# Eighteen weight chunks converted from DRAM to DRAM ahead of their use, x and y rows on GpSimd's queue, group 1's gates moved

## The chip, the cores and the metric

The kernel runs on the 8 cores of one Trainium2 chip. The metric is the device time of the slowest core in microseconds. Each core computes one of the eight prompt sequences (4,096 tokens, width 1,024) and a share of the sample batch (16 of its 128 sequences, 8 new tokens each: one tile of 128 rows). No core waits for another.

## The reference

One decoder layer and a final norm, in float32. Everything has 1,024 columns unless said; the heads are four HGRN2 heads of 128 and eight attention heads of 64 over two key/value heads.

```
xn = rmsnorm(h)
zq, zf, zi, zg, sq, sk, sv = split(xn @ w_in)         # 4 x 512, 512, 128, 128
o_hg  = rmsnorm(recurrence(silu(zq), 1 - f, zi, log f)) * silu(zg)   # f = lb + (1-lb) sigmoid(zf)
o_swa = softmax attention over the last 128 tokens, with a sink logit per head
h = h + concat(o_hg, o_swa) @ w_out
h = h + square(relu(rmsnorm(h) @ w_up)) @ w_down      # 4,096 wide
y = rmsnorm(h)
```

Outputs are `y` of prompt and sample, the last recurrent state and the last 128 keys and values of both. The recurrence `S_t = diag(f_t) S_{t-1} + k_t v_t^T`, `o_t = S_t^T q_t` is computed in blocks.

## The kernel before, in words

**Tiles and groups.** A sequence is 32 tiles of 128 rows, in 8 groups of four. Work is an ordered list of tokens (`full_plan`), each with a planned time, and all five engines walk the same list and pick out what is theirs: TensorE the matmuls, ScalarE the evictions, activations and statistics, VectorE the elementwise work, SyncE (SP) most DMAs, GpSimd (POOL) casts. `period(p)` is the MLP of group p (tokens `up`, `dn`), with the recurrence and attention of group p+1 (`att_items`), its output projection (`out`) and the input projections of group p+2 (`zf zq zg sq sk zi`) with its gates (`ga gs ge gm`, one set for each of four heads: ScalarE and VectorE work that turns `zf` into decays). `prologue` holds the projections of groups 0 and 1, the attention of group 0 and its `out(0,j,nh)`. The sample tile's tokens begin with `m`; most of them lie in period 6. `mp(s)` is GpSimd's copy and decay of sample state s.

**Weights.** `wall` in DRAM holds 24 chunks of 128 x 4,096 float32 (2.10 MB): 0 to 5 input projection (5 is half size), 6 and 7 output projection, 8 to 15 up, 16 to 23 down. SBUF has a ring of six slots (`s_wr`) of one chunk in bfloat16 (1.05 MB). `with_loads` assigns each use in the plan a slot and a way of loading, in the order of use. A "cast" is a DMA on GpSimd's queue (q0) from `wall` to the slot, which converts on the way (L1555; L1552 for chunk 5). A "copy" is a DMA on SP's queue (q1) from `wbf`, a bfloat16 copy of the chunks in DRAM. `wbf` is filled by SP's stores from the slot (token `wst`, L1652; L1649 for chunk 5). A load waits until the last use of its slot is through. Chunks 0 to 7 are stored at their first use; the others at the use that the table `STORE_AT` names (0 to 3), until which they are cast again. That makes 40 casts, 24 stores and 146 copies. The first uses after the projections come in the order 6, 7, 8, 9, 16, 20, 10, 11, 17, 21, 12, 13, 18, 22, 14, 15, 19, 23.

```
        if cid in stored:
            kind.append(("copy", False))
        else:
            keep = cid < 8 or epoch >= STORE_AT[cid]
            kind.append(("cast", keep))
```

**Rows.** SP loads x rows (`xload`: a residual row tile into its place, `xstage`: an early copy for the statistics) 512 KB a tile, stores y rows when the last norm is done (`n3s`), and transposes normed rows by DMA (L1669, `n1t`, `n2t`). Statistics (`n1a`, ScalarE, L848) are the first thing that a group's projections need. SP takes its instructions in the order of the list; a wait there holds up all behind it. Two copies of the sample's caches go from DRAM to DRAM on SP in periods 3 and 4, 960 KB each.

**The end of the prologue.** `zg` of group 1 is planned at 107, 114, 116 and 118 (ScalarE applies `Silu`, L860), its gates at 99.5, 105, 110.5 and 115 (`Exp`, `Ln`). Attention tiles 0 to 3 of group 0 begin at 41, 61.5, 78.5 and 95.5.

Of the kernel before, what the change touches and what calls it, by code (L numbers as in the profile page):

```python
# [21 lines left out]
NXB = 2  # L22
EPS = 1e-6
NEG = -1.0e30
STORE_AT = {14: 0, 15: 0, 19: 0, 23: 0, 18: 0, 22: 0, 8: 1, 9: 1, 16: 1, 20: 1, 12: 1, 13: 1, 10: 2, 11: 2, 17: 3, 21: 3}


class Count:
# [38 lines left out]
def prologue(at):  # L67

    ev = [(at - 9, ("xload", 0, j)) for j in range(G)]
    for j in range(G):  # L70
        ev += [(at - 8 + j, ("n1a", 0, j)), (at - 8 + j + 0.2, ("n1s", 0, j)), (at - 8 + j + 1.5, ("n1b", 0, j))]
    ev.append((at - 3, ("lb",)))
    ev += [(at - 2, ("xload", 1, j)) for j in range(G)]

    def steps(kind, g, times):
        for i, o in enumerate(times):
            ev.append((at + o, (kind, g, i)))
            if kind == "zi":
                ev.append((at + o + 1.8, ("sv", g, i)))

    def row(first, n):
        return [first + STEP * i for i in range(n)]

    steps("zf", 0, row(0, 4))
    steps("zq", 0, row(8, 4))
    for j in range(G):
        o = at + 16.5 + 1.9 * j
        ev += [(o, ("n1a", 1, j)), (o + 1.6, ("n1s", 1, j)), (o + 4.5, ("n1b", 1, j))]
    steps("sq", 0, (19.5, 21.5, 23.5, 25.5))
    ev += gate_items(0, at + 24.5, 3.4, (0.0, 0.9, 2.2, 4.0))  # L90
    steps("sk", 0, (28.0,))
    steps("zi", 0, (31.5, 33.7, 35.9, 45.2))
    steps("zf", 1, row(38.3, 4))
    steps("zg", 0, row(50.9, 4))
    steps("zq", 1, row(57.8, 4))
    steps("sq", 1, (47.4, 49.1, 69.5, 72.0))
    steps("sk", 1, (74.0,))
    steps("zi", 1, (83.0, 86.0, 97.5, 100.0))
    for j, b in enumerate((41.0, 61.5, 78.5, 95.5)):
        late = {"ho": 58.6, "pv": 59.4} if j == 0 else {}  # L100
        ev += [(at + late.get(t[0], o), t) for o, t in att_items(0, j, b, ATT0)]
    for j, o in enumerate((78.0, 90.5, 103.0, 110.0)):
        o += at
        ev += [(o, ("out", 0, j, 0)), (o + 1.9, ("out", 0, j, 1)), (o + 4.5, ("n2a", 0, j)), (o + 6.4, ("n2s", 0, j)),
               (o + 9.6, ("n2b", 0, j))]
    for h, o in enumerate((99.5, 105.0, 110.5, 115.0)):
        ev += [(at + o + d, (k, 1, h)) for k, d in (("ga", 0.0), ("gs", 0.9), ("ge", 2.4), ("gm", 4.2))]
    steps("zg", 1, (107.0, 114.0, 116.0, 118.0))
    return ev, at + 121.0
# [110 lines left out]
def with_loads(plan):  # L220

    uses = []
    user = {}
    for i, t in enumerate(plan):
        key = use_of(t)
        if key is None:
            continue
        if key not in user:  # L230
            user[key] = len(uses)
            uses.append([key, i, i])
        uses[user[key]][2] = i
    kind = []
    stored = set()
    for (cid, epoch), a, z in uses:
        if cid in stored:
            kind.append(("copy", False))
        else:
            keep = cid < 8 or epoch >= STORE_AT[cid]  # L240
            kind.append(("cast", keep))
            if keep:
                stored.add(cid)
    ends = {}
    for u, (key, a, z) in enumerate(uses):
        ends.setdefault(z, []).append(u)
    starts = {a: u for u, (key, a, z) in enumerate(uses)}
    free = [(i, None) for i in range(NSLOT)]
    info = {}
    new = []  # L250
    nxt = 0
    keep_last = None
    late = []

    def load():
        nonlocal nxt
        while nxt < len(uses):
            epoch = uses[nxt][0][1]
            can = [f for f in free if not (f[0] == NSLOT - 1 and epoch >= NG - 2)]
            if not can:  # L260
                return
            free.remove(can[0])
            info[nxt] = (uses[nxt][0][0], can[0][0], can[0][1]) + kind[nxt]
            new.append(("wload", nxt))
            nxt += 1

    load()
    for i, t in enumerate(plan):
        new.append(t)
        if i in starts and info[starts[i]][4]:  # L270
            late.append(("wst", starts[i]))
        if t == ("zi", 0, 0) or t[0] not in ("zf", "zq", "sq", "sk") or t[1] > 1:
            if any(x == ("zi", 0, 0) for x in new):
                new += late
                late.clear()
        for u in ends.get(i, ()):
            free.append((info[u][1], u))
            if info[u][1] == NSLOT - 1:
                keep_last = plan[uses[u][2]]
        load()  # L280
    last = {u: plan[z] for u, (key, a, z) in enumerate(uses)}
    return new, info, user, last, keep_last

# [39 lines left out]
def build_program(known):  # L323
# [1168 lines left out]
    def pool_program(pool):  # L1492
# [41 lines left out]
        pool.affine_select(out=seqmask[:, :], in_=seqmask[:, :], pattern=[[8, 16]], base=7, channel_multiplier=-1, compare_op=ge,  # L1534
                           fill=0.0).then_inc(s("const"), 1)
        C.put("const", "const", 4)
        for t in plan:
            k = t[0]
            if k == "wload":
                u = t[1]  # L1540
                cid, slot, old, how, keep = winfo[u]
                if how == "cast":
                    if u == 0:
                        pool.wait_ge(*on(("stage", 0, 2)))
                    elif u == 2:
                        pool.wait_ge(*on(("stage", 1, 2)))
                    if old is not None:
                        pool.wait_ge(*full((wlast[old], "o")))
                        if winfo[old][4]:
                            pool.wait_ge(*on(("wst", old)))  # L1550
                    if cid == 5:
                        pool.dma_start(out=wring[slot][:, :, 0:256],  # L1552
                                       in_=wall_d[cid].rearrange("p (a b) -> p a b", a=8)[:, :, 0:256]).then_inc(s("wc%d" % slot), 16)
                    else:
                        pool.dma_start(out=WR[slot][:, :], in_=wall_d[cid]).then_inc(s("wc%d" % slot), 16)  # L1555
                    C.at(("wload", u), "wc%d" % slot, 16)
            elif k == "mcl":
                pool.wait_ge(*full((("sv", NG - 1, 3), "o")))
                for i in range(2):
# [24 lines left out]
    def sp_program(sp):  # L1584
# [5 lines left out]
                sp.dma_start(out=lnmix, in_=lnmix_d).then_inc(s("lnmix"), 16)  # L1590
        for dst, src in ((lbl, lbl_d), (hgn, hgn_d), (sinkb, sinkb_d), (sinkS, sinkS_d)):
            sp.dma_start(out=dst, in_=src).then_inc(s("cst"), 16)
        holder = {}
        finals = []
        for t in plan:
            k = t[0]
# [8 lines left out]
                sp.dma_start(out=dst[:, 0:120, :], in_=src[:, 8:128, :]).then_inc(s("kvc"), 16)  # L1605
            if k in ("xload", "xstage"):
                g, j = t[1:]
                if k == "xload" and g == 0:
                    continue
                if k == "xload" and g == SG:  # L1610
                    sp.wait_ge(*on("mgated"))
                    sp.dma_start(out=XS, in_=xs_d).then_inc(s("xS"), 16)
                    C.at(("x", SG, 0), "xS", 16)
                    continue
                first = k == "xload" and g == 1 and ("stage", 1, j) not in C.made
                i = stage_slot(g, j) if k == "xstage" else (g % 2) * 4 + j
                if i in holder:
                    sp.wait_ge(*on(holder[i]))
                if first and j == 0:
                    sp.wait_ge(*on(("wload", 0)))  # L1620
                src = xs_d if g == SG else x_d[(g * G + j) * 128:(g * G + j + 1) * 128, :]
                sp.dma_start(out=xres[i], in_=src).then_inc(s("x%d" % i), 16)
                if k == "xstage" or first:
                    C.at(("stage", g, j), "x%d" % i, 16)
                    holder[i] = ("gated", 1, 3) if first and i < 6 else ("normed", "n1", g, j)
                else:
                    C.at(("x", g, j), "x%d" % i, 16)
                    holder[i] = ("y", g, j)
            elif k == "wload":
                u = t[1]  # L1630
                cid, slot, old, how, keep = winfo[u]
# [77 lines left out]
                                 in_=st_d[sq + 3].rearrange("h d v -> d h v")).then_inc(s("s0%d" % i), 16)  # L1709
                    C.at(("s0", sq + 3), "s0%d" % i, 16)  # L1710
            elif k == "n3s":
                g, j = t[1:]
                sp.wait_ge(*on(("normed", "n3", g, j)))
                if g == SG:
                    sp.dma_start(out=ys_d, in_=XS).then_inc(s("yS"), 16)
                    C.at(("y", SG, 0), "yS", 16)
                else:
                    i = (g % 2) * 4 + j
                    sp.dma_start(out=y_d[(g * G + j) * 128:(g * G + j + 1) * 128, :], in_=xres[i]).then_inc(s("y%d" % i), 16)
                    C.at(("y", g, j), "y%d" % i, 16)  # L1720
                finals.append(("y", g, j))
            elif k == "spo":
                sp.wait_ge(*on(("S_bf", NG - 1, 3)))
                for h in range(4):
                    sp.dma_start(out=sp_d[h], in_=Sst[:, h * 128:(h + 1) * 128]).then_inc(s("spo"), 16)
# [78 lines left out]
```

## Time and profile before

| | us |
|---|---|
| median of 3 runs (lowest to highest) | 1636.78 (1636.58 to 1643.59) |
| the profiled execution | 1656.9 |
| its span, core 6, the slowest | 1655.9 |
| spans of the other seven cores | 1621.9 to 1643.0 |

| engine, core 6 | busy us | share |
|---|---|---|
| TensorE, matmul | 1514.6 | 91% |
| VectorE | 849.7 | 51% |
| ScalarE | 811.7 | 49% |
| GpSimd | 59.8 | 4% |
| q1 (SP's DMAs) | 251.08 MB | 48.6% of 16 engines |
| q0 (GpSimd's DMAs) | 42.47 MB | 16.4% of 16 engines |

The share is of the span of core 6. The 16 DMA engines serve both queues. A core's granted clock is TensorE's, 1.00 being full speed. The periods of core 6 begin at 189.2, 394.9, 601.2 and 780.4.

### The profile page before, as it was taken

How to read it: one execution, taken by the hardware profiler on the slowest of the kernel's cores; microseconds unless marked ns; L12 is line 12 of the kernel's file. 1: busy time of each engine (PE TensorE's matmuls, PEld its weight loads, DVE VectorE, ACT ScalarE, POOL GpSimd, SP SyncE). 2: the span in 40 equal slices, each digit the busy share in tenths (PEclk: the TensorE clock that was granted, in tenths of full speed). 3: DMA queues.
4: the chain of work that ended last, by engine and by line, in shares of the span. 5: the costliest groups of instructions: out<-in, count | busy, mean ns of one | idle time of the engine just before them, and what ended most of it. 6: DMA issues, size and time to landing. Idle time of an engine off the chain costs nothing.

```text
span 1655.9 us, 28057 instructions; the slowest of 8 cores (1621.9 to 1655.9 us)
## 1 busy us (share of the span) xinstructions
PE 1514.6 (91%) x8265; PEld 716.5 (43%) x8427; DVE 849.7 (51%) x1774; ACT 811.7 (49%) x1867; POOL 59.8 (4%) x107
## 2 busy tenths in 40 slices
PE   4776799999939999999999999999999987899997
PEld 2333344444414444444444444444444543444444
DVE  2646344436624375644655375437664375665223
ACT  4545744426425364545555356636554444453234
POOL 2000000000000000000000000000000021200000
PEclk9899788889969999999999999999999999999999
DMA  8953757889996668664885575574746368547321
GB/s 179 229 122 55 154 103 149 227 233 183 250 144 199 184 149 260 208 186 157 247 240 172 163 254 169 173 193 174 258 155 187 108 150 272 173 147 229 130 107 65
DMA packets 131793, 295.36 MB, mean 178 GB/s; under 512 B 67616, under 2 KB 93216, under 8 KB 105760
## 3 DMA queue, kind: packets, MB, share of 16 engines
q1 hardware_dynamic: 120832, 251.08, 48.6%
q0 software_dynamic: 10816, 42.47, 16.4%
q8 instruction: 76, 1.25, 0.3%
q14 instruction: 69, 0.57, 0.1%
HBM read 275.13 MB, written 48.63 MB: 196 GB/s over the span
## 4 chain that ended last, share of the span: by engine, by line
PE 76%; DMA 9%; ACT 6%; issue 4%; DVE 4%; SPq 1%; ACTq 0%; DVEq 0%; POOL 0%; POOLq 0%; another core or an unknown queue 0%
PE pb L582 35%; PE pb L718 23%; PE pb L589 10%; DMA s_wr<-wall 4%; DMA wbf<-s_wr 2%; ACT s_rl L998 1%; PE pb L598 1%; DMA s_xres<-x 1%; ACT s_Pr L957 1%; PE pb L699 1%; PE pb L651 1%; PE pb L685 1%; ACT s_junk L848 1%; PE pb L835 1%; DMA y<-s_xres 1%
## 5 line engine op out<-in xcount | busy, mean ns | idle before, releaser
L582 PE MATMUL pb<-s_hnT,s_wr 128*128 128x512 bf16 x1991 | 477.2, 391 | 32.7 <-DMA s_wr<-wall 25.2
L718 PE MATMUL pb<-s_wr,s_aT 128*128 128x512 bf16 x1991 | 471.6, 386 | 16.7 <-ACT s_aT L1004 12.9
L1121 DVE TENSOR_TENSOR s_xres<-pb,s_xres 128x512 f32<-128x512 f32 x320 | 219.2, 689 | 303.8 <-PE pb L718 214.6
L582 PEld LDWEIGHTS pb<-s_hnT,s_wr 128*128 128x128 bf16 x2048 | 198.2, 100 | 269.6 <-issue 80.5
L718 PEld LDWEIGHTS pb<-s_wr,s_aT 128*128 128x128 bf16 x2048 | 197.0, 99 | 258.9 <-issue 70.8
L998 ACT ACTIVATE s_rl<-pb 128x512 bf16<-128x512 f32 x256 | 152.4, 595 | 209.2 <-PE pb L582 202.4
L582 PE MATMUL pb<-s_XN,s_wr 128*128 128x512 bf16 x931 | 211.4, 385 | 12.8 <-DMA s_wr<-wall 11.5
L1004 ACT ACTIVATE s_aT<-s_rl 128x512 bf16<-128x512 bf16 x256 | 161.2, 630 | 27.0 <-ACT s_rl L998 2.4
L582 PEld LDWEIGHTS pb<-s_XN,s_wr 128*128 128x128 bf16 x952 | 93.7, 99 | 125.5 <-issue 18.9
L589 PE MATMUL pb<-s_wr,s_omT 128*128 128x512 bf16 x500 | 119.0, 398 | 5.7 <-ACT s_omT L987 4.7
L957 ACT ACTIVATE s_Pr<-pb,s_mneg 128x128 bf16<-128x128 f32 x256 | 90.2, 365 | 57.2 <-DVE s_mneg L1262 57.2
L848 ACT ACTIVATE s_junk<-s_xres 128x1024 bf16<-128x1024 f32 x69 | 72.6, 1053 | 73.9 <-DVE s_xres L1121 65.9
L860 ACT ACTIVATE s_U<-pb 128x512 bf16<-128x512 f32 (+1 forms) x100 | 59.4, 596 | 79.9 <-PE pb L582 62.2
L1189 DVE CAST s_U<-pb 128x512 bf16<-128x512 f32 x32 | 22.0, 687 | 145.1 <-PE pb L582 144.5
L589 PEld LDWEIGHTS pb<-s_wr,s_omT 128*128 128x128 bf16 x512 | 51.5, 101 | 70.7 <-issue 21.8
L1113 DVE SCALAR_TENSOR_TENSOR s_xnb<-s_xres,s_rs,s_lnmix 128x1024 bf16<-128x1024 f32 x33 | 42.3, 1281 | 54.0 <-ACT s_rs L854 45.2
L589 PE MATMUL pb<-s_wr,s_XN 128*128 128x512 bf16 (+2 forms) x440 | 64.0, 302 | 4.0 <-ACT s_U L860 1.9
L1244 DVE COPY_PREDICATED pb<-s_before,pb 128x256 f32<-128x256 uint16 x124 | 46.9, 423 | 39.0 <-PE pb L651 39.0
L987 ACT CAST s_omT<-pb 128x512 bf16<-128x512 f32 x32 | 18.6, 582 | 92.6 <-PE pb L699 92.6
L1316 DVE TENSOR_TENSOR s_PT<-pb,s_wprev 128x1024 bf16<-128x1024 bf16 x31 | 21.2, 685 | 78.7 <-PE pb L685 78.7
L860 ACT ACT_TABLE_LOAD x13 | 16.7, 1283 | 88.0 <-PE pb L582 87.9
L957 ACT ACTIVATION_READ_ACCUMULATOR s_Pr<-pb,s_mneg 128x1 f32 x256 | 52.3, 204 | 0.0
(217 smaller groups left out, 1379.4 us busy)
## 6 DMA issues: line engine op xcount, KB each, us to landing
s_wr<-wbf SPq DMA_DIRECT2D x140, 1024.0 KB, 5.8
s_wr<-wall POOLq DMA_DIRECT2D x39, 1024.0 KB, 11.2
s_xres<-x SPq DMA_DIRECT2D x60, 512.0 KB, 6.9
wbf<-s_wr SPq DMA_DIRECT2D x23, 1024.0 KB, 11.7
y<-s_xres SPq DMA_DIRECT2D x32, 512.0 KB, 6.7
s_SGR<-st SPq DMA_DIRECT2D x16, 256.0 KB, 4.4
ss<-s_SGR SPq DMA_DIRECT2D x16, 256.0 KB, 3.2
s_wr<-wbf SPq DMA_DIRECT2D x6, 512.0 KB, 4.5
```

The lines of the kernel that those rows point to most:

```text
L582: m = pe.matmul(PB[b][:, :], lhsT=W[:, k, col:col + 128], rhs=rhs[:, k, :], start=(k == 0), stop=(k == 7))
L589: m = pe.matmul(PB[b][:, 0:c1 - c0], lhsT=lhs[:, k, j * 128:(j + 1) * 128], rhs=W[:, k, c0:c1], start=(k == 0), stop=(k == 7))
L718: m = pe.matmul(PB[b][:, :], lhsT=aT[:, f, j * 128:(j + 1) * 128], rhs=W[:, f, :], start=(f == 0), stop=(f == 7))
L848: act.activation(out=junk[:, :], in_=xs_[:, :], func=AF.Square, accum_out=ssq[i][:, 0:1]).then_inc(s("ssq"), 1)
L860: act.activation(out=dst, in_=PB[b][:, cols], func=func, scale=scale).then_inc(s("free%d" % b), 1)
L957: m = act.activation(out=Pr[j % 2][:, hd, :], in_=PB[b][:, gg * 256 + 128:(gg + 1) * 256], func=AF.Exp, scale=0.125, bias=mneg[:, hd:hd + ...
L998: act.activation(out=r[:, :], in_=PB[b][:, :], func=AF.Relu).then_inc(s("free%d" % b), 1)
L1004: act.activation(out=aT[:, i, :], in_=r[:, :], func=AF.Square).then_inc(s("aT"), 1)
L1113: dve.scalar_tensor_tensor(out=xnb[r % NXB][:, :], in0=xs_[:, :], scalar=rs[norm_no[key] % NSTAT][:, 0:1], in1=ln[:, :], op0=ALU.mult, op1 ...
L1121: dve.tensor_tensor(out=h, in0=PB[b][:, :], in1=h, op=ALU.add).then_inc(s("free%d" % b), 1)
L1189: dve.tensor_copy(out=qsT[g % 2][:, h, :], in_=PB[b][:, :]).then_inc(s("free%d" % b), 1)
L1244: m = dve.copy_predicated(out=sc[:, :, 128:256], mask=before[:, :].bitcast(U16).unsqueeze(1).broadcast_to([128, 2, 128]), data=sc[:, :, 0: ...
```

## The change

- `STORE_AT` goes. Only the six input projection chunks are cast into slots and stored as before.
- The other eighteen are converted by one DMA each on GpSimd's queue from `wall` to `wbf`, both in DRAM (token `conv`), one behind the other in order of first use, right behind the last of the six casts. Each has a semaphore. All slot loads of these chunks are copies by SP, which wait for it.
- x rows (from the staged rows of group 2 on, the sample's too) and y rows are issued by GpSimd instead of SP. x rows of groups 0 and 1 stay on SP. `holder` names what must be over before a row's place is filled again.
- The gates of group 1 are planned at 74, 80, 86 and 92 instead of 99.5, 105, 110.5 and 115, between attention tiles 1 and 2.

```diff
-    for h, o in enumerate((99.5, 105.0, 110.5, 115.0)):
+    for h, o in enumerate((74.0, 80.0, 86.0, 92.0)):
...
-    stored = set()
+    stored = set(range(NPROJ, NCH))
     for (cid, epoch), a, z in uses:
         if cid in stored:
             kind.append(("copy", False))
         else:
-            keep = cid < 8 or epoch >= STORE_AT[cid]
-            kind.append(("cast", keep))
-            if keep:
-                stored.add(cid)
+            kind.append(("cast", True))
+            stored.add(cid)
...
+    turn = sorted(range(NPROJ, NCH), key=lambda cid: first_use[cid])
+    at = max(i for i, t in enumerate(new) if t[0] == "wload" and info[t[1]][3] == "cast")
+    new[at + 1:at + 1] = [("conv", cid) for cid in turn]
...
+        holder = {i: ("y", 0, i) if i < 4 else ("gated", 1, 3) if i < 6 else ("normed", "n1", 1, i - 4) for i in range(8)}
...
+            elif k == "conv":
+                pool.dma_start(out=wbf_d[t[1]], in_=wall_d[t[1]]).then_inc(s("conv%d" % t[1]), 16)
+                C.at(("stored", t[1]), "conv%d" % t[1], 16)
+            elif k in ("xload", "xstage"):
+                g, j = t[1:]
+                if k == "xload" and (g == 0 or g == 1 and not staged):
+                    continue
+                staged = True
...
+                pool.wait_ge(*on(holder[i]))
+                src = xs_d if g == SG else x_d[(g * G + j) * 128:(g * G + j + 1) * 128, :]
+                pool.dma_start(out=xres[i], in_=src).then_inc(s("p%d" % i), 16)
...
+            elif k == "n3s":
+                g, j = t[1:]
+                pool.wait_ge(*on(("normed", "n3", g, j)))
...
+                    pool.dma_start(out=y_d[(g * G + j) * 128:(g * G + j + 1) * 128, :], in_=xres[i]).then_inc(s("y%d" % i), 16)
```

SP's code for the same rows is removed, but for the first rows of group 1.

## Rows read from the trace of the kernel before

**Rows 1.** Page, busy tenths of core 6 in 40 slices of 41.4 us.

```profile
PE   4776799999939999999999999999999987899997
...
DMA  8953757889996668664885575574746368547321
```

**Rows 2.** Windows of core 6: length, engines busy us (count), clock, DMA share, GB/s.

```profile
189.00:395.00 206.00, 203.70 (x923) 89.02 (x942) 90.07 (x193) 94.95 (x218) 7.41 (x14) 0.85 0.79 183
395.00:601.00 206.00, 177.32 (x928) 82.31 (x945) 100.25 (x208) 94.31 (x222) 3.18 (x6) 0.93 0.85 186
601.00:780.00 179.00, 174.90 (x921) 81.45 (x938) 100.36 (x208) 94.01 (x221) 2.12 (x4) 1.00 0.68 197
...
189.00:330.00 141.00, 139.09 (x627) 59.75 (x640) 62.73 (x155) 70.33 (x172) 5.29 (x10) 0.81 0.75 168
```

**Rows 3.** Core 3's first two groups, same columns; spans and clocks of two cores.

```profile
190.00:391.00 201.00, 179.30 (x933) 81.93 (x934) 89.58 (x193) 93.95 (x217) 7.41 (x14) 0.95 0.84 188
391.00:584.00 193.00, 178.85 (x960) 82.74 (x958) 100.27 (x209) 95.40 (x225) 3.35 (x7) 0.97 0.84 199
...
core 0: 1643.0 us, clock 0.971
...
core 3: 1640.3 us, clock 0.974
```

**Rows 4.** Timeline: start, us, engine, line, op, out<-in, idle before <-releaser.

```profile
455.25 0.53 POOL L1555 DMA_DIRECT2D s_wr<-wall  x1 [14.96 <-DMA wbf<-s_wr]
...
493.61 1.91 PE L582 MATMUL pb<-s_hnT,s_wr 128*128 128x512 bf16 x4 [25.19 <-DMA s_wr<-wall]
```

**Rows 5.** Line 1669, the transposes: landing in 440 to 480, in 800 to 1120.

```profile
DMA to landing us min/median/max: 35.2/38.9/42.5
...
DMA to landing us min/median/max: 3.0/4.0/7.4
```

**Rows 6.** Timeline of GpSimd; landing of its casts of 30 to 60.

```profile
36.77 1.08 POOL L1555 DMA_DIRECT2D s_wr<-wall  x2
80.70 0.53 POOL L1555 DMA_DIRECT2D s_wr<-wall  x1 [42.85 <-PE pb L582]
...
DMA to landing us min/median/max: 11.0/20.7/26.2
```

**Rows 7.** Timeline of SyncE: the first three stores.

```profile
57.92 1.60 SPq L1652 DMA_DIRECT2D wbf<-s_wr  x3
```

**Rows 8.** Timeline of TensorE: `out(0,0,0)` and the first `up`.

```profile
118.90 1.89 PE L589 MATMUL pb<-s_wr,s_omT 128*128 128x512 bf16 x8
...
189.20 1.01 PE L582 MATMUL pb<-s_hnT,s_wr 128*128 128x512 bf16 x2 [3.40 <-ACT s_hnT L875]
```

**Rows 9.** Timeline of ScalarE, first and last of seven table loads.

```profile
162.76 1.28 ACT L860 ACT_TABLE_LOAD   x1 [3.92 <-PE pb L582]
...
186.05 1.28 ACT L860 ACT_TABLE_LOAD   x1
```

**Rows 10.** Timeline of TensorE in the sample tile.

```profile
1388.87 0.25 PE L756 MATMUL pb<-s_U,s_wr 128*128 128x8 bf16 x4 [7.39 <-POOL s_wr L1574]
```

**Rows 11.** DMA of 400 to 409: queue: packets, MB, share of 16 engines.

```profile
q0 software_dynamic: 205, 1.43, 103.1%
```

**Rows 12.** DMA of 65 to 77.

```profile
q1 hardware_dynamic: 1582, 4.49, 103.4%
```

**Rows 13.** DMA of 416 to 426.

```profile
q0 software_dynamic: 176, 1.31, 82.4%
q1 hardware_dynamic: 177, 0.66, 17.4%
```

**Rows 14.** DMA of core 2 from 1008.5 to 1012.9.

```profile
DMA packets 103, 1.43 MB, mean 326 GB/s; under 512 B 32, under 2 KB 32, under 8 KB 32
...
q1 hardware_dynamic: 103, 1.43, 76.2%
```

**Rows 15.** Timeline of ScalarE, first statistics of group 2.

```profile
245.58 1.04 ACT L848 ACTIVATE s_junk<-s_xres 128x1024 bf16<-128x1024 f32 x1
```

More of the change, by code:

```diff
@@ L24 @@
 NEG = -1.0e30
-STORE_AT = {14: 0, 15: 0, 19: 0, 23: 0, 18: 0, 22: 0, 8: 1, 9: 1, 16: 1, 20: 1, 12: 1, 13: 1, 10: 2, 11: 2, 17: 3, 21: 3}
+NPROJ = 6
 class Count:
@@ L280, in with_loads @@
         load()
+    first_use = {}
+    for (cid, epoch), a, z in uses:
+        first_use.setdefault(cid, a)
+    turn = sorted(range(NPROJ, NCH), key=lambda cid: first_use[cid])
+    at = max(i for i, t in enumerate(new) if t[0] == "wload" and info[t[1]][3] == "cast")
+    new[at + 1:at + 1] = [("conv", cid) for cid in turn]
     last = {u: plan[z] for u, (key, a, z) in enumerate(uses)}
@@ L1536, in pool_program @@
         C.put("const", "const", 4)
+        holder = {i: ("y", 0, i) if i < 4 else ("gated", 1, 3) if i < 6 else ("normed", "n1", 1, i - 4) for i in range(8)}
+        staged = False
         for t in plan:
@@ L1556, in pool_program @@
                     C.at(("wload", u), "wc%d" % slot, 16)
+            elif k == "conv":
[6 more added lines that the diff above has]
+                staged = True
+                if k == "xload" and g == SG:
+                    pool.wait_ge(*on("mgated"))
+                    pool.dma_start(out=XS, in_=xs_d).then_inc(s("xS"), 16)
+                    C.at(("x", SG, 0), "xS", 16)
+                    continue
+                i = stage_slot(g, j) if k == "xstage" else (g % 2) * 4 + j
+                pool.wait_ge(*on(holder[i]))
+                src = xs_d if g == SG else x_d[(g * G + j) * 128:(g * G + j + 1) * 128, :]
+                pool.dma_start(out=xres[i], in_=src).then_inc(s("p%d" % i), 16)
+                if k == "xstage":
+                    C.at(("stage", g, j), "p%d" % i, 16)
+                    holder[i] = ("normed", "n1", g, j)
+                else:
+                    C.at(("x", g, j), "p%d" % i, 16)
+                    holder[i] = ("y", g, j)
+            elif k == "n3s":
+                g, j = t[1:]
+                pool.wait_ge(*on(("normed", "n3", g, j)))
+                if g == SG:
+                    pool.dma_start(out=ys_d, in_=XS).then_inc(s("yS"), 16)
+                    C.at(("y", SG, 0), "yS", 16)
+                else:
+                    i = (g % 2) * 4 + j
+                    pool.dma_start(out=y_d[(g * G + j) * 128:(g * G + j + 1) * 128, :], in_=xres[i]).then_inc(s("y%d" % i), 16)
+                    C.at(("y", g, j), "y%d" % i, 16)
             elif k == "mcl":
@@ L1592, in sp_program @@
             sp.dma_start(out=dst, in_=src).then_inc(s("cst"), 16)
-        holder = {}
         finals = []
@@ L1607, in sp_program @@
                 g, j = t[1:]
[L1608 to L1628, printed above, removed]
+                if k == "xload" and g == 1 and ("stage", 1, j) not in C.made:
+                    if j == 0:
+                        sp.wait_ge(*on(("wload", 0)))
+                    sp.dma_start(out=xres[4 + j], in_=x_d[(G + j) * 128:(G + j + 1) * 128, :]).then_inc(s("x%d" % (4 + j)), 16)
+                    C.at(("stage", 1, j), "x%d" % (4 + j), 16)
             elif k == "wload":
@@ L1711, in sp_program @@
             elif k == "n3s":
[L1712 to L1721, printed above, removed]
+                finals.append(("y",) + t[1:])
             elif k == "spo":
```

## The prediction

> **What bounds the kernel now.** I read the page first. TensorE is busy nine tenths or more in nearly every slice from the fifth on, except around slice 11, where the DMA engines are full [rows 1]. So beyond the prologue a change pays only where TensorE waits. The windows by group show how much that is. On core 6 the first two MLP groups take 206 us each and the third 179, with equal work in all three [rows 2]: 27 us are lost in each of the first two. They are not the same loss. In the first TensorE is busy for 203.7 us of it: its clock was granted at 0.81 of full speed up to 330 [rows 2], so it was slow and didn't wait. In the second it was busy for 177 of 206, so it waited. On core 3, whose clock is at 0.95 and more, the two groups lose 22 and 14 us, both by waiting [rows 3]. The other seven cores end by 1643.0 [rows 3], near the median of the runs (1636.8), so core 6's slow clock is a thing of this execution, and I go by core 3. The timeline of core 6 names the waits. A cast chunk issued at 455.3 is waited for by TensorE for 25.2 us, until 493.6 [rows 4]. Transposes beside casts take 35 to 43 us from issue to landing, those after the last cast 3.0 to 7.4 [rows 5]. What is lost is lost where GpSimd's casts meet SP's transposes, and a kernel without casts after the prologue would not have it.
>
> In the prologue the order is: four casts issued up to 37.8 us, the last 26.2 us after its issue, so at 63.5 [rows 6]; SP's stores of the projection chunks from 57.9 on [rows 7]; `out(0,0,0)`, which needs chunk 6, at 118.9; the first `up` at 189.2 [rows 8].
>
> **What goes.** Of 40 cast loads 34 go, the 18 first uses and 16 repeats, and the 18 stores of those chunks. The casts beside transposes are gone, so I take away the whole 36 us of core 3. If the loss were not the casts' (the bound on the other side) nothing would come back; equal work at 179 us in the third group speaks against that. Core 3: span 1640.3 and 1.0 around it (the profiled execution took 1656.9, its span 1655.9), less 36, is 1605.3. Core 6, with both of its 27 us away, comes to 1656.9 - 54 = 1602.9; with the slow clock left, to 1630.
>
> **Gates.** `ga` to `gm` of group 1 move from among `zg(1,*)` to the stretch after attention tile 1. In the tail ScalarE loads a table seven times from 162.8 to 186.1, at 1.28 us, as `Silu` of `zg` alternates with `Exp` and `Ln` [rows 9]. With the gates away five are left: -2.6. The gates' own work on ScalarE (four Activates and copies each, some 2 us, for three heads) leaves the tail too; part of it comes back as DVE work between tiles 1 and 3. I take -8 us and bounds of -12 and +4.
>
> **Sample tile.** GpSimd now waits for normed rows and for y stores before `mp(1)`. TensorE already stands 7.39 us for `mp(4)` in that stretch [rows 10]. The new wait may take the place of that one (0) or come on top (+7); I take +2. Other x and y rows are 8 packets per DMA engine each and hidden by their lead of half a group: 0. Sum so far: 1605.3 - 8 + 2 = 1599.3.
>
> **The eighteen conversions.** They stand right behind the last prologue cast, and GpSimd waits for nothing between them. At about 0.53 us each [rows 6] all are queued before 50 us, while in the kernel before the casts came one by one as slots fell free. Each reads 2.10 MB and writes 1.05 MB. Such a transfer isn't in the trace, so I bound it. Below: a cast to SBUF alone runs at 1.43 MB in 9 us [rows 11], 6.6 us for a chunk, if the write to DRAM costs nothing more. Above: read and write add up; stores alone move 4.49 MB in 12 us [rows 12], 2.8 us a chunk, so 9.4. Between the two I take 8.0. All together: 18 x 8.0 = 144 us (119 to 169), from 63.5 on.
>
> The Trainium skill (HBM Reference, Specifications) gives a core about 358 GB/s of its pair's bandwidth: an estimate by it would be 3.15 MB / 358 = 8.8 us and 158 us in all. The trace's own two rates, 318 GB/s of reads and 374 of writes, lie on either side.
>
> That load by itself would be hidden. What isn't is the queue behind it on SP. Where both queues have work they take turns packet by packet: between 416 and 426 us q0 moved 176 packets and q1 177, though a q0 packet is a row of 8 KB of cast output and a q1 packet one of 4 KB [rows 13]. How long a conversion's packets are the trace doesn't show. Both its ends are contiguous, and the one DRAM-to-DRAM copy there is (960 KB) was merged: 71 large packets made 1.43 MB, which 55 of 8 KB and 16 of 60 KB give [rows 14]. So I take long ones, 16 or 32 per chunk, one or two per engine.
>
> Now count SP's packets per engine from 63.5 on, in order. Store 0, just issued [rows 7], has about half of its 8 left, stores 1, 2 and 4 have 8 each, and the store of chunk 5 has 64 of 512 bytes (half the columns, so 1,024 row pieces; SP issues it behind the first three). Then the copy of chunk 6, 8, which before was a cast issued at 80.7 [rows 6] and is now last in that line; store 5, 8; the copy of chunk 7, 8. That is 116 packets. Each that meets a conversion waits for one packet of it. Long packets: 18 to 36 per engine are all there are, so SP gets 18 to 36 turns in 144 us and the rest when the conversions are over. They end at 63.5 + 144 + 6 = 213.5; the some 89 packets left, half of them tiny, take 15 more: chunk 7 lands at 228. `out(0,0,1)` wanted it 4 us after 118.9. The stall is 228 - 123 = 105 us. With 6.6 us a conversion it is 80, with 9.4 it is 131.
>
> **The rule beside it.** The Trainium skill (DMA: Bandwidth & Descriptors, Queues, rings and completion order) says that each DMA engine goes round robin over the queues with work, by packet. The counts 176 and 177 agree. It speaks against this change as the counts do, and by it the result would be the same.
>
> What the stall hides: nothing else is waiting for it, since GpSimd's x rows for group 2 come behind the conversions at about 215, and group 2's statistics are themselves put off by the stall. Later chunks are then all converted, and a copy takes half of what a cast took. TensorE restarts at a low clock as after 493.6, a few us, in the bounds.
>
> **The sum.** 1599.3 + 105 = 1704.3, say 1704. Its own bounds: 1679 and 1730. The profiled execution before was 20 us above the median of its runs because of core 6's clock and jams; the sum holds neither, so it stands against the median of 1636.8 as it is: 1.04.
>
> **Rivals.**
> - *Short packets* (128 rows of 8 KB, as a cast to SBUF has). Each of SP's 116 waits for one eighth of a conversion, 1.0 us, and takes 0.06 to 0.31 itself: 116 x 1.0 + 22 = 138, chunk 7 at 201, stall 78 us, 1677 (6.6 and 9.4 us a conversion: 1658 and 1698). For it: a cast's rows; against it: the merged copy.
> - *The conversions run beside everything else* (the other side). SP's packets don't queue behind them, because a DRAM-to-DRAM packet doesn't hold its engine as a cast's does, or because the six stores are through by 80 as now. Chunk 6 needs conversion 1 alone, done by 73; the last is done by 213, before group 0's end, and each in its turn. No stall: 1599; with x rows of group 2 some us late, up to 1620. For it: the 4.4 us in which that one DRAM-to-DRAM copy passed had the engines busy for 76% of it [rows 14], 3.4 us. It decides if SP's stores land before 100 us.
> - *x rows on GpSimd's queue jam the transposes as casts did.* A transpose would take 7.4 us, the worst of [rows 5], instead of 4.0: with no slack 3 us in each of six groups, +18 on top of 1599: 1617. Against it: the rows are short and not cast.
> - *Bandwidth alone binds.* The 116 packets slip by, but group 2's x rows come behind everything: 57 MB of conversions and some 15 MB of stores and copies from 63.5 on, at 374 GB/s [rows 12] or 318 (2.86 MB read in 9 us [rows 11]), end at 256 to 290. ScalarE's statistics of group 2, now at 245.6 [rows 15], come 10 to 44 us late: 1609 to 1643.
>
> **Chances.** Long packets with the stall 0.42, short packets 0.20, bandwidth alone 0.10, beside everything 0.20, x rows jam 0.08. Predicted: 1704. Leaving out no more than 2 in 10 means reaching to the case without a stall, with the gates at their -12: 1595 to 1730; the likeliest one alone: 1679 to 1730. Under 1628.6 (faster by over 0.5%, which is about what a measurement here tells from no change) lie the last two and half of bandwidth alone: 0.33. Within 0.5%, to 1645: its other half, 0.05. Slower: 0.62.
>
> **What would show it.** Right: in the profile after, conversions queued by 50 us, TensorE idle from about 119 or 123 until after 200, waiting for a DMA `s_wr<-wbf`; SP's store of chunk 5 landing over 50 us after its issue; groups 0 and 1 after the stall at 179 to 182 us each. Conversions ending at 182 to 233 size the 8.0. The first `up` would come some 8 us earlier than 189.2 plus the stall. Wrong: stores landed by 90 us, `out(0,0,0)` on time, and the total near 1600; or TensorE stopped behind ScalarE's statistics of group 2, which is the bandwidth case. If groups 0 and 1 still took over 190 us each without casts, the loss was not theirs.

## The result, and the profile after

The changed kernel takes 1749.53 us (median of 4 runs, 1746.45 to 1794.4) against 1640.18 us before, measured beside it. The ratio is 1.0652, 95% interval 1.0592 to 1.0712: slower by 6.5%. The forecast was 1704 and a range up to 1730. That it would lose, and where, was forecast; how much was not. (In some runs the cores of one half of the chip get a lower clock and the time is longer; the ratios here leave such runs out, the medians don't.)

The page of the profiled execution (1746.45 us, core 6), the rows that answer to [rows 1], with the granted clock in tenths:

```profile
span 1745.4 us, 28201 instructions; the slowest of 8 cores (1733.4 to 1745.4 us)
...
PE   4850016799999999999999999999989998899997
...
PEclk9985558999999999999999999999999999999999
DMA  8999992345647454746475647564855558557431
```

TensorE does nothing in slices 4 and 5, and the DMA engines are full from slice 2 to 6. Before, that stretch was the second half of the prologue. The windows of core 6 (columns as in [rows 2]): the stall, the rest of the prologue, groups 0 and 1, and the period that begins with group 5.

```profile
118.00:254.00 136.00, 0.00 (x0) 0.00 (x0) 1.66 (x2) 2.24 (x5) 0.00 (x0) 0.52 0.99 141
254.00:324.20 70.20, 47.52 (x275) 23.28 (x276) 40.53 (x92) 38.20 (x89) 2.15 (x4) 0.82 0.37 132
324.20:505.80 181.60, 177.86 (x940) 81.94 (x941) 89.38 (x193) 94.23 (x218) 2.12 (x4) 0.99 0.47 151
505.80:684.80 179.00, 176.38 (x952) 81.89 (x950) 100.20 (x208) 94.23 (x222) 6.38 (x12) 1.00 0.57 186
1221.90:1419.70 197.80, 188.93 (x1104) 91.82 (x1101) 102.37 (x211) 100.72 (x238) 7.82 (x14) 0.98 0.57 173
```

Groups 0 and 1 took 206 us each in [rows 2]; now 181.6 and 179.0. The conversions' place in time is in GpSimd's timeline, with their times from issue to landing, and what they did to SP in SP's (columns as in [rows 4]), with the landing of the one copy issued between 180 and 200:

```profile
36.93 5.41 POOL L1564 DMA_DIRECT2D wbf<-wall  x11
...
50.58 1.96 POOL L1564 DMA_DIRECT2D wbf<-wall  x4 [3.20 <-issue]
...
DMA to landing us min/median/max: 37.9/122.1/193.7
```

```profile
57.44 1.78 SPq L1674 DMA_DIRECT2D wbf<-s_wr  x3
59.31 0.65 SPq L1671 DMA_DIRECT2D wbf<-s_wr  x1
60.05 122.33 SPq L1674 DMA_DIRECT2D wbf<-s_wr  x1
182.58 23.44 SPq L1664 DMA_DIRECT2D s_wr<-wbf  x1
...
s_wr<-wbf SPq DMA_DIRECT2D x1, 1024.0 KB, 71.3
```

```profile
254.07 3.57 PE L593 MATMUL pb<-s_wr,s_omT 128*128 128x512 bf16 x8 [136.47 <-DMA s_wr<-wbf]
```

All eighteen were queued by 52.5 and the last landed at 245.7. The last store of those first five needed 122 us only to be issued, the copy of chunk 6 was issued at 182.6 and landed at 253.9, and `out(0,0,0)` waited 136.5 us for it. Between 120 and 180 the two queues moved (packets, MB, share of 16 engines; answers to [rows 13]):

```profile
q0 software_dynamic: 275, 5.87, 89.6%
q1 hardware_dynamic: 276, 2.02, 8.2%
```

They took turns one to one. The conversions' packets were 32 KB each, 32 per chunk and two per engine; 5.87 MB are 179 of them, and q0's other records are marks of 4 bytes. Each held its engine for 60 x 16 x 0.896 / 179 = 4.8 us; the median of single ones was 4.72 to 4.78 on the eight cores. Over the whole stretch from 63.5 to 245.7 SP's packets held an engine for 7.2% of 182.2 us, 13 us:

```profile
q1 hardware_dynamic: 1657, 4.71, 7.2%
```

The difference by stages, from the start of each stage's first matmul:

| us | core 6 | core 3 | forecast (core 3) |
|---|---|---|---|
| `out(0,0,0)` later | +135.2 | +131.3 | +105 |
| from there to the first `up` | -0.2 | -1.6 | -8 |
| groups 0 and 1 | -51.4 | -32.4 | -36 |
| periods 5 and 6 (sample tile) | +8.4 - 2.8 | +6.5 - 2.9 | +2 |
| all, with +0.5 and less elsewhere | +89.5 | +100.9 | +63 |

The spans say the same: 1655.9 to 1745.4 and 1640.3 to 1741.2.

### The profile page after: what moved, and what is told of

Its sections match the earlier page's. It is cut to its first block, busy times and chain, and to the rows that moved or that the text cites. A ratio compares the mean times of both kernels' runs of the same rounds, so it can differ in the third digit from the quotient of the medians.

```text
span 1745.4 us, 28201 instructions; the slowest of 8 cores (1733.4 to 1745.4 us)
## 1 busy us (share of the span) xinstructions
PE 1501.0 (86%) x8427; PEld 709.9 (41%) x8427; DVE 848.4 (49%) x1774; ACT 807.5 (46%) x1865; POOL 95.8 (5%) x177
## 4 chain that ended last, share of the span: by engine, by line
PE 74%; another core or an unknown queue 8%; ACT 6%; DMA 5%; issue 4%; DVE 3%; ACTq 0%; POOL 0%; SPq 0%; DVEq 0%; POOLq 0%
PE pb L586 33%; PE pb L722 23%; PE pb L593 10%; DMA s_xres<-x 2%; ACT s_Pr L961 2%; ACT s_rl L1002 2%; DMA s_wr<-wall 1%; PE pb L602 1%; PE pb L703 1%; PE pb L655 1%; DMA y<-s_xres 1%; PE pb L689 1%; ACT s_junk L852 1%; PE pb L839 1%
## 5 line engine op out<-in xcount | busy, mean ns | idle before, releaser
L586 PE MATMUL pb<-s_hnT,s_wr 128*128 128x512 bf16 x2048 | 468.6, 382 | 8.8 <-ACT s_rl L1002 4.8
L586 PEld LDWEIGHTS pb<-s_hnT,s_wr 128*128 128x128 bf16 x2048 | 194.7, 98 | 240.1 <-issue 25.5
L593 PE MATMUL pb<-s_wr,s_omT 128*128 128x512 bf16 x512 | 116.7, 389 | 138.8 <-DMA s_wr<-wbf 136.5
L947 ACT COPY s_kt_tok<-pb 128x512 bf16<-128x512 bf16 x32 | 18.6, 581 | 194.8 <-PE pb L640 194.8
L1579 POOL DMA_DIRECT2D s_xres<-x x52 | 27.6, 532 | 841.5 <-DVE s_xnb L1117 569.0
```

Source lines behind the costliest of these rows:

```text
L586: m = pe.matmul(PB[b][:, :], lhsT=W[:, k, col:col + 128], rhs=rhs[:, k, :], start=(k == 0), stop=(k == 7))
L593: m = pe.matmul(PB[b][:, 0:c1 - c0], lhsT=lhs[:, k, j * 128:(j + 1) * 128], rhs=W[:, k, c0:c1], start=(k == 0), stop=(k == 7))
L1579: pool.dma_start(out=xres[i], in_=src).then_inc(s("p%d" % i), 16)
```

## The experiments

**Half of the conversions ahead (e2).** Changed kernel; GpSimd issues the other nine when chunk 7's copy has landed.

```diff
             elif k == "conv":
+                if t[1] == 21:
+                    pool.wait_ge(*on(("wload", wuser[(7, -1)])))
```

> Nine conversions as in the changed kernel; GpSimd issues the other nine only when the first copy of chunk 7 has landed. Theory of turns (18 packets of 32 KB per DMA engine instead of 36, each 4.75 us plus 0.3 for SP's packet): the first nine end at 63.5 + 18 x 5.05 = 154, chunk 6 lands at about 165, so the stall before out(0,0,0) is 45 to 52 us instead of 136.5. The other nine then take some 90 us more and delay the copies of group 0 one by one, which gives part of it back. Rival, bandwidth alone (the stall is as long as all bytes ahead of chunk 6 take at the rate of the whole): SP's own 5.5 MB are all that is ahead, and the stall was not made by the number of conversions; it would stay above 100 us.

Measured: 1677.7 us (one run). `out(0,0,0)` began at 161.6 to 169.4 on the eight cores. Core 2, TensorE's waits:

```profile
PE pb L593 <- DMA s_wr<-wbf: 50.0, 1, 50.0
```

The conversions queued ahead set the stall: 36 packets per engine give 136 us, 18 give 50, as expected (45 to 52). The rival of above 100 us falls. Whether their number or their bytes count, this run doesn't tell; e3 and e9 change the packets and leave the bytes. The other nine cost some 14 us again in group 0 (195.5 us instead of 182).

**Short pieces (e3).** Changed kernel; pieces of 2 KB.

```diff
-                pool.dma_start(out=wbf_d[t[1]], in_=wall_d[t[1]]).then_inc(...)
+                for half in range(2):
+                    rows = slice(half * 64, half * 64 + 64)
+                    pool.dma_start(out=wbf_d[t[1]][rows, :].rearrange("p (a b) -> a p b", a=4),
+                                   in_=wall_d[t[1]][rows, :].rearrange("p (a b) -> a p b", a=4)).then_inc(...)
```

> Each conversion is two DMAs over 64 rows, written in pieces of 1,024 elements (2 KB of output) in an order that can't be merged into long packets. Theory of turns: SP's packets wait for a packet of 2 KB (0.3 us by the changed kernel's 4.75 us for 32 KB) instead of 32 KB; 116 of them take 116 x 0.6 = 70 us at most, chunk 7 lands by about 135, the stall is under 20 us, and the total is between 1600 and 1630. Rival, bandwidth alone: the size of a packet changes nothing, chunk 6 still lands at about 250 and the total stays at 1740 to 1750. Third: short pieces cost more per byte, the conversions last 300 us or more, and the stall moves into group 0: 1650 to 1740.

Measured: ratio 1.2028 (1.1983 to 1.2072). `out(0,0,0)` was on time (118.3 on core 6) and `out(0,0,1)` 14 us late at 136.7, so SP did get through between short packets, and the first theory's stall of under 20 us came about. But group 0 took 525 to 530 us. GpSimd's timeline, and the queues between 200 and 230:

```profile
131.48 0.85 POOL L1566 DMA_DIRECT2D wbf<-wall  x1 [13.19 <-issue]
146.61 0.84 POOL L1566 DMA_DIRECT2D wbf<-wall  x1 [14.28 <-issue]
```

```profile
q0 software_dynamic: 2093, 1.08, 22.0%
```

The engines stood 78% idle of q0's work; each half chunk was issued some 14 us after the last, GpSimd idle in between for nothing that the profile shows. So the 16 engines are not the limit here; that it lies on GpSimd's side of the queue is what is left, and no run shows where. The total is the third theory's outcome, with another cause than it named, and worse than its figure.

**Row packets (e9).** Changed kernel; 128 packets of 8 KB per chunk.

```diff
-                pool.dma_start(out=wbf_d[t[1]], in_=wall_d[t[1]])
+                pool.dma_start(out=wbf_d[t[1]].rearrange("(a p) e -> p a e", a=2),
+                               in_=wall_d[t[1]].rearrange("(a p) e -> p a e", a=2))
```

> The changed kernel with each conversion written in rows of 8 KB that can't be merged (128 packets per chunk, 8 per DMA engine, instead of 32 of 32 KB). A packet of 2 KB took 0.17 us and one of 32 KB 4.75, so one of 8 KB takes between 0.69 and 1.19 us. Theory of turns: SP's 116 packets per engine wait for one each, 116 x (0.69 to 1.19 + 0.3) = 115 to 173 us from 63.5 on, so chunk 7 lands at 180 to 236, the stall is 57 to 113 us instead of 136 and the total 1667 to 1723. Rival, bytes alone decide: packets of another size change neither the rate nor the order, the stall stays within 5 us of 136.

Measured: 1722.8 us in the profiled execution. Core 6, TensorE's waits, and q0 between 120 and 180:

```profile
PE pb L593 <- DMA s_wr<-wbf: 106.6, 2, 88.1
...
q0 software_dynamic: 876, 6.39, 95.4%
```

107 us in two waits instead of 136 in one, at the high end of what was expected, since an 8 KB packet held its engine for 1.17 us (6.39 MB are 780 of them, and 60 x 16 x 0.954 / 780 = 1.17). Same bytes, other packets, another stall: this was the forecast's rival "short packets". Its 78 us went by 1.0 us a packet; with 1.17 its sum gives 116 x 1.17 + 22 = 158 and a stall of 98.

**Conversions paced (e7), and in rows (e10).** x and y rows back on SP; the first two conversions at once, each later one when an earlier chunk's copy has landed. e10 adds e9's edit.

```diff
             elif k == "conv":
+                ahead = {8: (6, -1), 9: (7, -1), 16: (8, 0), 17: (9, 0), 21: (16, 0), 12: (20, 0), ...}
+                if t[1] in ahead:
+                    pool.wait_ge(*on(("wload", wuser[ahead[t[1]]])))
```

> Rows on SP, gates early, and all eighteen conversions, but paced: the first two right behind the casts, each later one only when an earlier chunk's copy has landed (three to five uses ahead of its own). Theory of turns: 4 packets of 32 KB per engine stand between SP and chunk 6, 20 us, so SP is through by 105 and there is no stall at out(0,0,0); a copy still meets up to two packets of 4.75 us for each conversion in the queue, so group 0 may lose 5 to 20 us: total 1600 to 1625. Rival (conversions cost too much wherever they stand, 182 us of full DMA engines beside group 0's copies and group 2's transposes): group 0 takes 210 us or more, total 1630 to 1650.

> The paced kernel (rows on SP, gates early) with each conversion in rows of 8 KB (8 packets per engine and conversion, 1.1 us each, instead of 2 of 4.75). Theory of turns: a copy of 8 packets waits at most 8 x 1.1 us beside conversions instead of 8 x 4.75, so the copies of group 0 land in 10 to 15 us instead of 40 to 55; a transpose of 64 packets waits for all conversion packets in either case. The conversions last as long in all. Group 0 gains 5 to 15 us of its 27: total 1615 to 1627. Rival, the sum of DMA work decides group 0: it stays at 203 to 210 us, total 1628 to 1634.

Measured: e7 1631.1 us, ratio 0.9961 (0.9930 to 0.9992); e10 1636.9 us, 0.9954 (0.9932 to 0.9975). The first five stores had landed by 98 and chunk 6 by 100.5 (core 5 of e7) and `out(0,0,0)` was on time, at 113.0 to 118.0. But group 0 took 200.6 to 210.3 us in e7 and 208 to 213 in e10, group 1 179. Core 5 of e7, GpSimd's first wait for chunk 6, then groups 0 and 1:

```profile
100.96 0.50 POOL L1566 DMA_DIRECT2D wbf<-wall  x1 [62.53 <-DMA s_wr<-wbf]
...
188.80:399.10 210.30, 182.42 (x939) 83.28 (x940) 89.51 (x193) 94.58 (x218) 3.96 (x8) 0.93 0.90 197
399.10:578.20 179.10, 176.38 (x953) 81.95 (x951) 100.23 (x208) 94.53 (x222) 0.00 (x0) 1.00 0.55 186
```

No stall, so pacing does what the theory of turns says of the prologue. On group 0 and the total (1631, not 1600 to 1625) e7's rival is nearer. The expectation that e10's short packets would free group 0 fell: with the packets cut to a quarter, group 0 took no less. With the DMA engines 90% busy in it, I read that as the sum of the work deciding there; no run takes the work away and keeps all else. There are no casts in either group 0, so its loss is not one of casts alone.

**Stores at the first use (e8).** Kernel before; no conversions, no repeated casts, gates early.

```diff
-STORE_AT = {14: 0, 15: 0, 19: 0, 23: 0, 18: 0, 22: 0, 8: 1, ...}
+STORE_AT = {cid: 0 for cid in range(8, 24)}
```

> The kernel before with two edits: every chunk is stored at its first use (no repeated casts, 18 stores in group 0), gates early. No conversions. If what group 1 lost before (14 to 27 us) was made by repeated casts, group 1 takes 179 us; group 0 keeps its loss or loses more by the stores (190 to 215 us). Total 1620 to 1630. Rival: the stores in group 0 jam it by as much as group 1 gains, total 1635 to 1645.

Measured: ratio 0.9970 (0.9939 to 1.0002). Core 6, groups 0 and 1:

```profile
188.20:394.20 206.00, 178.73 (x921) 82.21 (x940) 89.47 (x193) 94.25 (x218) 5.29 (x10) 0.94 0.88 221
394.20:573.30 179.10, 175.18 (x933) 81.82 (x950) 100.12 (x208) 94.28 (x222) 0.00 (x0) 1.00 0.59 186
```

Group 1's loss is gone on all cores without a conversion, so it came with the repeated casts and the stores that `STORE_AT` put beside them; which of the two, this run doesn't tell, as it moves both out. (On core 7 of the kernel before, group 1 took 179.0 us with them: they don't always cost.) The total gained less than expected, since group 0 took 204.9 to 211.8 us on seven cores and 194.8 on one. Cast or converted, the eighteen first loads cost group 0 as long as they run beside it.

**The gates (e1, e5).** e1: the changed kernel with the gates late again; e5: the kernel before with them early. One line each: `enumerate((99.5, 105.0, 110.5, 115.0))` against `enumerate((74.0, 80.0, 86.0, 92.0))`.

> The changed kernel with group 1's gates back at their old times. If the move of the gates is what shortened the stretch from zg(1,0) to the first up (29.2 us before, 20.6 after, core 6), that stretch is 29 us again and the total is some 8 us above the changed kernel's: about 1755. Rival: the stretch is shorter because ScalarE and VectorE had the whole stall to catch up; then it stays near 21 us and the total is the changed kernel's, 1746 to 1750.

> The kernel before with only group 1's gates moved to 74, 80, 86 and 92. In the changed kernel the move took 8.4 us from the stretch zg(1,0) to the first up and, by the run with late gates, cost 4.8 us between out(0,0,0) and zg(1,0). If that holds without the stall, the first up comes 3 to 4 us earlier than before (about 184 to 186 on the cores) and the total is 0 to 5 us lower. Rival, the forecast's -8: first up near 180, total 1631.

Measured: e1 1751.2 us (one run), e5 ratio 1.0018 (0.9984 to 1.0053). In the changed kernel the table loads in the tail are five instead of seven, and `zg(1,0)` to the first `up` takes 20.6 us in the mean of the eight cores instead of 28.8; in e1 it is 29.1, so that is the gates' doing and not the stall's. But `out(0,0,0)` to `zg(1,0)` grows: in e5 49.5 us, before 42.5. From `out(0,0,0)` to the first `up` that leaves 69.9 us instead of 71.3, a gain of 1.4 where e5's expectation was 3 to 4. Most of the work moved; little of it went. e1's total lies between its two expectations.

**Rows on SP (e4).** The changed kernel with SP's code for x and y rows restored and GpSimd's removed.

> The changed kernel with all x and y rows issued by SP as before; conversions and gates as changed. Period 5 (from the first up of group 5 to that of group 6) took 189.5 us before and 197.8 after on core 6. If the rows on GpSimd's queue hold up the sample tile's GpSimd work, it is 190 again and the total is 1738 to 1742. Rival: the 8 us come from elsewhere, and the total stays at 1746 to 1750. The stall before out(0,0,0) is the same, 130 to 140 us, as SP's rows of group 2 come after it.

Measured: 1742.6 us, ratio 1.0643 (1.0613 to 1.0674); period 5 takes 191.3 us on core 6 instead of 197.8, 189.2 to 192.7 on all. So the rows on GpSimd cost some 6 us there; the last group takes 1.3 us more with them (148.0 us from its first `up` to the end, 146.7 in e4). ScalarE's waits, in the changed kernel from 1230 to 1290 and in e4 at the same place, show how:

```profile
ACT s_junk L852 <- DMA s_xres<-x: 11.0, 1, 11.0
ACT s_junk L852 <- DMA s_xres<-xs: 4.5, 1, 4.5
...
ACT s_junk L852 <- DMA s_xres<-x: 7.0, 1, 7.0
ACT s_junk L852 <- DMA s_xres<-xs: 2.0, 1, 2.0
```

In this period group 7's statistics are planned 8.5 us earlier than in the others, and on either queue the x rows stand behind the waits for y rows of the group before. So statistics wait in both kernels. On GpSimd's queue they wait longer, as y rows took 7.8 us from issue to landing in the median and x rows 9.7, in e4 5.8 and 6.9.

**A conversion by itself (e11).** e7 with eight transfers behind the last y row, each waited for: two whole conversions, a bfloat16 copy, a cast to SBUF, conversions of 16 rows and of 2 rows.

```diff
+        for i in range(8):
...
+            pool.dma_start(out=dst, in_=src).then_inc(s("probe"), 16)
+            pool.wait_ge(s("probe"), n)
```

> The paced kernel with eight transfers behind the last y row, each waited for before the next, from and to places that nothing else uses: two whole chunks converted from DRAM to DRAM, one chunk copied from DRAM to DRAM in bfloat16, one chunk cast into SBUF, two conversions of 16 separate rows (one packet of 8 KB for each engine), two of 2 rows. Theory, DRAM traffic: the whole conversion takes about 10 us plus 2 us of latency alone as well, the cast to SBUF 6.6 plus 2, as both are limited to some 315 GB/s of reads and writes added up; a packet of 8 KB takes 1.1 us when all engines convert and 0.7 or less when two do. Rival, a property of the engine: an 8 KB packet of a conversion takes 1.1 us however few engines work. Second rival: the 10 us came from SP's packets between, and a lone conversion takes 6 to 8 us.

Measured on core 5, GpSimd's timeline (the wait is for the transfer before):

```profile
1641.44 0.52 POOL L1610 DMA_DIRECT2D scr<-wall  x1 [9.17 <-DMA scr<-wall]
1653.35 0.49 POOL L1610 DMA_DIRECT2D scr<-wbf  x1 [11.40 <-DMA scr<-wall]
1660.94 0.56 POOL L1610 DMA_DIRECT2D s_wr<-wall  x1 [7.10 <-DMA scr<-wbf]
1669.47 0.50 POOL L1610 DMA_DIRECT2D scr<-wall  x1 [7.97 <-DMA s_wr<-wall]
```

From the first packet's start to the last one's end, a whole conversion took 7.1 to 7.6 us in seven of sixteen cases and 8.8 to 10.4 in nine, a packet of 32 KB 3.0 to 4.65; the bfloat16 copy of the same chunk 3.5 to 5.9; the cast to SBUF 6.4 to 7.3, 0.62 per packet on every core. An 8 KB packet of a conversion took 0.8 to 1.0 with 16 engines at work and 0.7 to 1.1 with two. Neither theory holds as put. Even two engines alone need more than a cast to SBUF for the same row (0.62), so part is the transfer's own; but whole conversions have two speeds, and in the prologue, where all eight cores have conversions queued, a packet took 4.72 to 4.78 in the median, more than in any case here.

The two speeds follow a pattern, if each is placed by time from its own core's start. The four that began before 1634 took 7.3 to 7.6 us. In the stretch from 1638.9 to 1653 each of the eight cores ran one, and all eight took 8.8 to 10.4. Of the four after 1649 three took 7.1 to 7.2 and one 9.1. Cores that slow each other would give this. But the traces don't show that the cores start together, and the overlap was not controlled, so the cause stays open.

**Four converted early (e12).** The kernel before; all chunks stored at the first use, but 14, 15, 19 and 23 converted behind the cast of chunk 8, at about 115.

```diff
-    stored = set()
+    stored = set(EARLY)                       # EARLY = (14, 15, 19, 23)
...
-            keep = cid < 8 or epoch >= STORE_AT[cid]
+            keep = True
...
+    at = new.index(("wload", user[(8, 0)]))
+    new[at + 1:at + 1] = [("conv", cid) for cid in EARLY]
```

> The kernel before with two edits (gates late, rows on SP): every chunk is cast and stored at its first use, and of the chunks that come last (14, 15, 19, 23) none is cast; they are converted from DRAM to DRAM right behind the cast of chunk 8, at about 117, where the DMA engines are busy half the time. Theory: 8 packets of 4.75 us per engine fill 117 to 165; group 0 is rid of four casts and four stores, 37 us of DMA work, at 290 to 315, and takes 185 to 195 us instead of 206; group 1 takes 179. Total 1610 to 1625. Rival: the conversions delay the casts of 9, 16 and 20 and the first of group 0's copies by as much; group 0 stays at 200 to 210 and the total at 1628 to 1640.

Measured: 1624.9 us, ratio 0.9904 (0.9870 to 0.9939). Group 0 took 197.0 to 198.8 us, group 1 179. Core 6:

```profile
186.90:384.60 197.70, 180.15 (x922) 82.58 (x941) 89.59 (x193) 94.25 (x218) 3.17 (x6) 0.96 0.84 212
384.60:563.50 178.90, 175.00 (x932) 81.87 (x949) 100.33 (x208) 94.14 (x222) 0.00 (x0) 1.00 0.59 186
```

The total is at the upper edge of what the theory said, group 0 2 to 4 us above it. It is the fastest kernel of this study, by 1% against the kernel before, and faster than both that the study began with. The first `up` came at 186 to 192, in the mean at 188.4 where it was 188.1 before, so the four conversions cost the prologue nothing that shows, with little of SP's queued behind them.

## Why the prediction was right and where it failed

*What bounds the kernel; what goes.* Right for this kernel. Without casts after the prologue groups 0 and 1 take 182 to 183 and 179 us on all eight cores, and core 6's clock in group 0 is 0.99. Core 3 got back 32.4 of 36 us; the rest is group 0, which still takes 182. The reason given is too narrow: with no cast beside its transposes, group 0 took 200.6 to 213 us in e7 and e10. The gain there came because the conversions were over before group 0 began, and that is what the stall paid for. The forecast added the two as if each stood by itself.

*SP's queue behind the conversions.* Right in kind, step by step: queued by 52.5; long packets, two per engine; turns one to one; stores and the copy of chunk 6 stuck; TensorE idle until a DMA `s_wr<-wbf`. e2, e3 and e9 show that number and size of the packets set the stall. The Trainium skill (DMA: Bandwidth & Descriptors, Queues, rings and completion order) has engines alternate between queues by packet; 275 and 276 agree.

*The failed step: "Between the two I take 8.0."* By itself a conversion took two packets of 4.75 us on each engine, one behind the other: 9.5 us, at the upper bound of 9.4 and not between the bounds. (With SP's packets between them it is (245.7 - 63.5) / 18 = 10.1.) Eighteen make 171 us where the forecast had 144: +27. SP's packets between them took 13 us of each engine where it had 6, and the first conversion began some 3 us before the last cast was through. So on core 6 the conversions ended at 245.7 instead of 213.5, +32. From there `out(0,0,1)` took 15 us more, as forecast. 105 + 32 = 137, and `out(0,0,1)` came 137.8 us late (123.1 to 260.9). The upper bound, read and write added up, fits what the prologue shows; no row spoke for a value under it. Why a conversion takes that long stays open, as e11 has some of 7.1 us. The Trainium skill (HBM Reference, Specifications) led to an estimate of 8.8 us; in the prologue a conversion took 9.5.

*Gates, "I take -8 us".* Failed: the tail did shrink, by 8.4 us in e5, without any stall, but 7.0 came back ahead of it. I had counted the work that leaves the tail and hardly what it displaces where it goes. In the changed kernel the stretch to the first `up` is 0.2 us shorter on core 6 and 1.6 on core 3. The bounds of -12 and +4 hold that.

*Sample tile, +2, and "other x and y rows", 0.* Periods 5 and 6 cost +3.6 us on core 3 and +5.6 on core 6, but by another wait than named. It is the other x rows, taken as hidden, that came late for ScalarE in period 5 (e4: some 6 us), where the statistics that need them are planned 8.5 us earlier.

*Range.* Its top of 1730 was the long-packet case with conversions of 9.4 us and every other term in its middle; with 9.5 the same working gives 1704 + 27 = 1731. The other terms carried the kernel past it. Core 3 in full: 1704.3, and 26.3 by the stall, 6.4 by the gates, 3.6 by group 0, 1.6 by the sample tile, make 1742.2, which is its span of 1741.2 and 1.0 around it. The forecast had bounds for gates (+4, 12 above what it took) and sample tile (+7, 5 above), and left them out of the top while it put the gates' -12 into the bottom. With them the top is 1747, two us short of the median.

## What to carry to other kernels

Here two DMA queues that share engines took turns by packet, so each packet of the one waited for a packet of the bulk transfer (4.75 us at 32 KB, 1.17 at 8 KB), until the bulk was through, however few bytes the other queue had. Count packets on both sides, put bulk work where the other queue has nothing urgent, and issue only as much as fits there. For a transfer kind that the trace doesn't show, don't take a value below the sum of its parts without a row that speaks for it, and put the bounds of every term into both ends of the range. Where work is moved, count what it displaces at its new place.

## What the hardware showed that was not expected

- A DRAM-to-DRAM conversion was cut into packets of 32 KB (32 per 1 MB written). In the prologue it took 9.5 us of each engine, and 7.1 to 10.4 from first packet to last with nothing else on the core's queues (e11); the same chunk cast into SBUF 6.4 to 7.3.
- The bfloat16 copy of a chunk from DRAM to DRAM went in 16 packets of 64 KB (e11).
- With 512 pieces of 2 KB a chunk, GpSimd's queue delivered half a chunk every 14 us while a packet took 0.17 us and the engines were 22% busy with them (e3).
- SP needed 122 us to issue one store (60.05) while its earlier ones were stuck, and 23 us for the copy behind it: transfers that don't get through held up the engine that issued them, as if the queue had been full.
